# Whole gate and up matrices per transfer, and a reordered routing, in a one-core mixture-of-experts block

### What does this kernel compute?

```python
hx = modulate(rmsnorm(x, g_mix), x_sh1, x_sc1)          # x: 256 x 1024, f32
hc = modulate(rmsnorm(ctx, g_mix), c_sh1, c_sc1)
# combined projection, pooling mixer, bidirectional SSM with the context's final state
x = x + x_g1 * (concat([pool_x, ssm_x]) @ w_out)
hx2 = modulate(rmsnorm(x, g_ffn), x_sh2, x_sc2)         # h * (1 + scale) + shift
eidx, gate = route(hx2, w_router, b_router)             # 32 experts, best group of 8, top 2
def expert(xb, e):                                      # w_gate, w_up: 1024 x 512, w_down: 512 x 1024
    return (silu(xb @ w_gate[e]) * (xb @ w_up[e])) @ w_down[e]
x = x + x_g2 * (sum of the two chosen experts, weighted)
out = rmsnorm(x, g_final)
```

### What does the change do?

- `gu_whole` fetches each of gate and up by one transfer of 2 MB, 16 KB a row, when both halves of a buffer are free. It serves experts 2 and 3 of round one and every expert of the later rounds but the last round's 2 and 3. TensorE waits for both transfers ahead of k chunk 0.
- The last round's expert 3 has its second half in two quarters (`gu_quarters`), and the last round's second scatter stands ahead of `gate_up` 3, not behind the transposes.
- The experts' shift is added by ScalarE where it takes the gathered tokens out of PSUM (two instructions in place of one), not by VectorE to all token rows; the row broadcast is 1024 wide, not 2048, and is issued later.
- The bias of the second modulation third is added on VectorE, in place of four matmuls and ScalarE's copy; its load stands later.
- The residual of the first 128 tokens is put into PSUM by TensorE (identity), not by ScalarE.

```diff
+        def gu_whole(eng, b, e):
+            for dst, src, done in ((Wg, w_gate, 0), (Wu, w_up, 1)):
+                eng.dma_start(dst[b].rearrange("p k f -> p (k f)"),
+                              src[0, e].rearrange("(p k) f -> p (k f)", k=KD)).then_inc(S(f"gu_in{b}{done}"), 16)
+        def gu_quarters(eng, b, e):
+            for c, done in ((4, f"gu_in{b}1"), (6, "gu_early")):
+                at = slice(F * c, F * c + 2 * F)
+                for dst, src in ((Wg, w_gate), (Wu, w_up)):
+                    eng.dma_start(dst[b].rearrange("p k f -> p (k f)")[:, at],
+                                  src[0, e].rearrange("(p k) f -> p (k f)", k=KD)[:, at]).then_inc(S(done), 16)
...
-            sp.dma_start(ra[:, 6144:8192], row_dram[0:1].broadcast_to([P, 2048])).then_inc(S("g1_in"), 16)
+                    sp.dma_start(g1b, row_dram[0:1, 0:D].broadcast_to([P, D])).then_inc(S("g1_in"), 16)
...
             def second_two(i):
                 for b in range(2):
-                    for half in range(2):
-                        sp.wait_ge(S("gu_half"), 8 * i + 2 * b + half + 1)
-                        gu_load(sp, b, (4 * i + 2 + b) % NE, half)
+                    sp.wait_ge(S("gu_half"), 8 * i + 2 * b + 2)
+                    gu_whole(sp, b, (4 * i + 2 + b) % NE)
...
             def next_two(i):
                 for b in range(2):
-                    for half in range(2):
-                        sp.wait_ge(S("gu_half"), 8 * i + 4 + 2 * b + half + 1)
-                        gu_load(sp, b, (4 * i + 4 + b) % NE, half)
+                    sp.wait_ge(S("gu_half"), 8 * i + 4 + 2 * b + 2)
+                    gu_whole(sp, b, (4 * i + 4 + b) % NE)
...
-            second_two(last_four)
+            last_two(last_four)
...
-                if k == 0:
+                if k == 0 and r == 0:
                     pe.wait_ge(S("bmod_in"), 16)
...
+            for n in range(2):
+                mm = pe.matmul(ps[:, n, :], ident, x2[:, n // 2, 512 * (n % 2):512 * (n % 2) + 512], start=True, stop=False,
+                               skip_group_check=True)
...
+                    elif whole and k == 0:
+                        for half in range(2):
+                            pe.wait_ge(S(f"gu_in{b}{half}"), 32 * i + 64 + 16 * (j // 2))
...
-                gate_up(i, 3)
+                if last:
+                    scatter(1)
+                gate_up(i, 3, False, last, 3 in whole)
                 turn_hidden(i, 2)
                 turn_hidden(i, 3)
-                if not first:
+                if not (first or last):
                     scatter(1)
...
-            four(0, False, True)
+            four(0, False, True, ())
...
+            four(1, False, False, (2, 3))
+            with pe.Fori(2, last_four) as i:
                 four(i, False)
-            four(last_four, True)
+            four(last_four, True, False, (0, 1))
...
-            for t in range(NT):
-                act.copy(ps[:, 2 * t:2 * t + 2, :].rearrange("p a n -> p (a n)"), x2[:, t, :]).then_inc(S("outs_started"), 1)
+            act.copy(ps[:, 2:4, :].rearrange("p a n -> p (a n)"), x2[:, 1, :]).then_inc(S("outs_act"), 1)
...
-                act.copy(xm[:, 2 * r:2 * r + 2], ps[:, GATHER[r], :].rearrange("p (k e s) -> p k e s", k=2, e=4)).then_inc(S("xm_ready"), 1)
+                for k in (2 * r, 2 * r + 1):
+                    mm = act.activation(xm[:, k], ps[:, GATHER[r], 256 * (k % 2):256 * (k % 2) + 256].rearrange("p (e s) -> p e s", e=4),
+                                        ACT.Identity, bias=sh2c[:, k:k + 1])
+                mm.then_inc(S("xm_ready"), 1)
...
+            tt(modrow[:, 1, :], modrow[:, 1, :], ps[:, 6, :], ALU.add).then_inc(S("modrow"), 1)
...
-                dve.scalar_tensor_tensor(h2P[:, t, ks].rearrange("p k q -> p q k"), hn[t].rearrange("p (q k) -> p q k", k=KD)[:, :, ks],
-                                         rstd2[:, t:t + 1], sh2b.rearrange("p (q k) -> p q k", k=KD)[:, :, ks],
-                                         ALU.mult, ALU.add).then_inc(S("h2_rows"), 1)
+                dve.tensor_scalar(h2P[:, t, ks].rearrange("p k q -> p q k"), hn[t].rearrange("p (q k) -> p q k", k=KD)[:, :, ks],
+                                  rstd2[:, t:t + 1], None, ALU.mult).then_inc(S("h2_rows"), 1)
```

More of the change, by code:

```diff
@@ L170, in hybrid_block @@
         g1b = ra[:, 6144:7168]
-        sh2b = ra[:, 7168:8192]
         gffb = ra[:, 4096:5120]
@@ L288, in _ @@
             sp.dma_start(vt[:, :], columns).then_inc(S("vec_in"), 16)
-            sp.dma_start(modrow[0:97:32], b_mod_rows.rearrange("j (r n) -> j r n", r=3)).then_inc(S("bmod_in"), 16)
             sp.dma_start(cst[:, :], consts).then_inc(S("cst_in"), 16)
@@ L296, in _ @@
             sp.dma_start(BC, ssm_bc).then_inc(S("bc_in"), 16)
+            sp.wait_ge(S("consts_set"), 3)
+            sp.dma_start(modrow[0:97:32], b_mod_rows.rearrange("j (r n) -> j r n", r=3)).then_inc(S("bmod_in"), 16)
             for k in range(KD):
@@ L345, in _ @@
             last_third(3, 0)
-            sp.wait_ge(S("mod1_row"), 16)
-            sp.dma_start(ra[:, 6144:8192], row_dram[0:1].broadcast_to([P, 2048])).then_inc(S("g1_in"), 16)
-            sp.dma_start(sh2c, row_dram[0, D:2 * D].rearrange("(p k) -> p k", k=KD)).then_inc(S("sh2c_in"), 16)
             sp.wait_ge(S("pool_mm"), 2)
@@ L354, in _ @@
                 last_third(j, 1)
+                if j == 0:
+                    sp.wait_ge(S("mod1_row"), 16)
+                    sp.dma_start(g1b, row_dram[0:1, 0:D].broadcast_to([P, D])).then_inc(S("g1_in"), 16)
+                    sp.dma_start(sh2c, row_dram[0, D:2 * D].rearrange("(p k) -> p k", k=KD)).then_inc(S("sh2c_in"), 16)
             sp.wait_ge(S("y_mm"), 1)
@@ L380, in _ @@
             early_load(sp, 1, w_up)
-            sp.wait_ge(S("outs_started"), NT)
+            sp.wait_ge(S("outs_started"), 1)
+            sp.wait_ge(S("outs_act"), 1)
             sp.wait_ge(S("ss2_ready"), NT)
@@ L389, in second_two, with last_two @@
                 for b in range(2):
+                    sp.wait_ge(S("gu_half"), 8 * i + 2 * b + 2)
+                    gu_whole(sp, b, (4 * i + 2 + b) % NE)
+            def last_two(i):
+                for b in range(2):
                     for half in range(2):
                         sp.wait_ge(S("gu_half"), 8 * i + 2 * b + half + 1)
-                        gu_load(sp, b, (4 * i + 2 + b) % NE, half)
+                        if b == 1 and half == 1:
+                            gu_quarters(sp, b, (4 * i + 2 + b) % NE)
+                        else:
+                            gu_load(sp, b, (4 * i + 2 + b) % NE, half)
             def downs(i, half):
@@ L565, in mod_chunk @@
                     mm = pe.matmul(ps[32 * j:32 * j + 32, bank, :], silc[:, k, :], w[:, 512 * j:512 * j + 512],
-                                   start=False, stop=(k == KD - 1))
+                                   start=(r == 1 and k == 0), stop=(k == KD - 1))
                 mm.then_inc(S("mod_used"), 1)
@@ L885, in _ @@
             gate_product().then_inc(S("gate_mm"), 1)
+            for n in range(2):
+                mm = pe.matmul(ps[:, n, :], ident, x2[:, n // 2, 512 * (n % 2):512 * (n % 2) + 512], start=True, stop=False,
+                               skip_group_check=True)
+            mm.then_inc(S("outs_started"), 1)
             pe.wait_ge(S("score"), 1)
@@ L915, in _, with gate_up @@
             gather(1)
-            def gate_up(i, j, early_half=False):
+            def gate_up(i, j, early_half=False, last=False, whole=False):
                 b = j % 2
@@ L926, in gate_up @@
                         pe.sem_inc(S("gu_in00"), 32)
-                    elif k % 4 == 0:
+                    elif whole and k == 0:
+                        for half in range(2):
+                            pe.wait_ge(S(f"gu_in{b}{half}"), 32 * i + 64 + 16 * (j // 2))
+                    elif last and k % 4 == 0:
+                        pe.wait_ge(S(f"gu_in{b}{k // 4}"), 32 * i + 96)
+                    elif not whole and k % 4 == 0:
                         pe.wait_ge(S(f"gu_in{b}{k // 4}"), 64 * i + 32 * (j // 2) + 32)
+                    if last and j == 3 and k == 6:
+                        pe.wait_ge(S("gu_early"), 64)
                     if j == 0 and k == 0:
@@ L992, in down, with four @@
                             mm.then_inc(S("down_mm"), 1)
-            def four(i, last, first=False):
-                gate_up(i, 0)
-                gate_up(i, 1)
+            def four(i, last, first=False, whole=range(4)):
+                gate_up(i, 0, whole=0 in whole)
+                gate_up(i, 1, whole=1 in whole)
                 turn_hidden(i, 0)
-                gate_up(i, 2, first)
+                gate_up(i, 2, first, last, 2 in whole)
                 turn_hidden(i, 1)
@@ L1015, in four @@
                         gather(r)
-            four(0, False, True)
-            pe.wait_ge(S("outs_started"), NT)
+            four(0, False, True, ())
```

(10 more changed lines are left out.)

### What does the profiler show before the change?

How to read it: one execution, slowest core, us unless ns; L and a number is a source line. 1 busy time by engine, 2 the same in 40 slices (tenths; PEclk the granted TensorE clock), 3 DMA queues, 4 the chain that set the end, 5 groups by cost and what they waited for, 6 DMA issues and landing times.

```text
span 637.0 us, 9413 instructions
## 1 busy us (share of the span) xinstructions
PE 577.5 (91%) x3798; PEld 244.4 (38%) x3798; DVE 198.2 (31%) x435; ACT 137.2 (22%) x240; POOL 52.6 (8%) x103
## 2 busy tenths in 40 slices
PE   1999999999698997999999899979969997999996
PEld 0455564566442342333334233323423342334331
DVE  7998699969800020010002001000200020010003
ACT  8661351041312120101112020201110111102112
POOL 3895000012000000000000000000000000000001
PEclk9999999999799999999999899989998998999999
DMA  8996387999999899999999999999999999999992
GB/s 330 420 399 265 111 335 269 387 412 419 422 420 421 322 424 422 421 422 389 425 422 422 421 423 422 422 421 423 422 422 421 422 422 422 422 423 417 418 401 82
DMA packets 43498, 246.94 MB, mean 388 GB/s; under 512 B 4664, under 2 KB 7368, under 8 KB 17616
## 3 DMA queue, kind: packets, MB, share of 16 engines
q1 hardware_dynamic: 41960, 243.93, 93.7%
q10 hardware_dynamic: 1160, 1.59, 0.7%
q0 software_dynamic: 352, 1.07, 0.5%
HBM read 244.46 MB, written 2.11 MB: 387 GB/s over the span
## 4 chain that ended last, share of the span: by engine, by line
PE 68%; DMA 23%; DVE 3%; ACT 3%; issue 1%; SPq 1%; POOL 0%; POOLq 0%; DVEq 0%
PE ps L935 24%; DMA wts<-in_w_up 19%; PE ps L986 17%; PE ps L902 5%; DMA wts<-in_w_mod 4%; PE ps L670 4%; PE ps L908 2%; PE ps L683 2%; PE ps L769 2%; PE ps L565 2%; ACT ra L1222 1%; PE ps L703 1%; PE ps L951 1%; PE ps L824 1%; DVE rc L1282 1%
## 5 line engine op out<-in xcount | busy, mean ns | idle before, releaser
L935 PE MATMUL ps<-wts,ra 128*64 128x512 f32 x504 | 234.0, 616 | 25.4 <-DMA wts<-in_w_up 25.4
L936 PE MATMUL ps<-wts,ra 128*64 128x512 f32 x504 | 234.0, 616 | 0.0
L935 PEld LDWEIGHTS ps<-wts,ra 128*64 128x64 f32 x504 | 67.9, 141 | 170.4 <-issue 132.4
L986 PE MATMUL ps<-wts,ra 128*32 128x512 f32 x512 | 111.6, 593 | 0.7 <-DVE ra L1282 0.7
L986 PE MATMUL ps<-rc,ra 128*32 128x512 f32 x512 | 111.6, 593 | 0.0
L1282 DVE TENSOR_TENSOR ra<-ra,ps 128x256 f32<-128x256 f32 x32 | 13.5, 421 | 261.3 <-ACT ra L1228 261.3
L1222 ACT COPY ra<-ps 128x512 f32<-128x512 f32 x32 | 33.5, 1048 | 219.1 <-PE ps L936 219.1
L936 PEld LDWEIGHTS ps<-wts,ra 128*64 128x64 f32 x504 | 67.9, 141 | 0.0
L986 PEld LDWEIGHTS ps<-wts,ra 128*32 128x32 f32 x512 | 29.1, 110 | 74.1 <-issue 73.1
L1282 DVE TENSOR_TENSOR cb<-ps,ra 128x512 f32<-128x512 f32 x32 | 22.1, 692 | 102.7 <-PE ps L986 102.7
L1217 ACT COPY ra<-ps 128x512 f32<-128x512 f32 x32 | 18.8, 586 | 146.2 <-PE ps L902 146.2
(11 more groups left out here) (241 smaller groups left out, 523.5 us busy)
## 6 DMA issues: line engine op xcount, KB each, us to landing
wts<-in_w_up SPq DMA_DIRECT2D x63, 1024.0 KB, 16.7
wts<-in_w_gate SPq DMA_DIRECT2D x63, 1024.0 KB, 15.2
rc<-in_w_down SPq DMA_DIRECT2D x28, 1024.0 KB, 21.1
wts<-in_w_down SPq DMA_DIRECT2D x28, 1024.0 KB, 17.2
wts<-in_w_mod SPq DMA_DIRECT2D x17, 1024.0 KB, 13.8
r<-in_w_mod SPq DMA_DIRECT2D x5, 1024.0 KB, 10.4
wts<-in_w_out SPq DMA_DIRECT2D x2, 2048.0 KB, 11.4
wts<-in_w_down SPq DMA_DIRECT2D x6, 512.0 KB, 16.7
```

The lines of the kernel that those rows point to most:

```text
L935: pe.matmul(ps[0:64, 4 + b, :], st, gate_k, start=(k == 0), stop=(k == KD - 1))
L936: mm = pe.matmul(ps[64:128, 4 + b, :], st, up_k, start=(k == 0), stop=(k == KD - 1))
L986: mm = pe.matmul(ps[32 * j:32 * j + 32, BANKS[n], :], hid[:, j, f, SLOTS * t:SLOTS * t + SLOTS], Wd[j][:, f, 512 * h:512 * h + 512], start ...
```

### How fast was the old version?

| | |
|---|---|
| time, median of 3 runs | 639.44 us (636.99 to 640.97) |
| profiled execution: its time, its span | 638.94 us, 637.0 us |
| TensorE matmul busy | 577.5 us (91%) |
| VectorE, ScalarE, GpSimd busy | 198.2, 137.2, 52.6 us |
| mean granted TensorE clock | 0.978 of full |
| DMA packets, bytes, mean rate | 43498, 246.94 MB, 388 GB/s |

### What was expected?

From about 112 us the kernel was taken as bound by DMA transfers (424 GB/s at full share), at the end by TensorE; 639.4 - 8.4 of gains + 7 of loss gave 638 us, between 631 and 645.

### Did it help?

Run time went up by 4.0%.

The changed kernel takes 665.03 us, the median of its runs (661.71 to 666.81), against 639.13 us before in the same comparison: 25.9 us more, a ratio of 1.040 (95% interval 1.0345 to 1.0456). The profiled execution has a span of 662.0 us, 25.0 us more than before.

A forecast was written before the change was run, and what follows sets the result against it.

The forecast's parts named there:

- 8.4 us of gains: Whole kernel: 3.8 us from 16 KB rows, 1.2 from the smaller row broadcast, some 2.9 at the end, at most 0.5 elsewhere.
- 7 us of loss: Rounds one and two: DMA queue dry for about 8 us, of which 1 was lost before, so 7 us lost for good.
- The bias on VectorE and the lighter routing: Before the expert rounds: together a gain of at most 0.5 us, since transfers are saturated over that stretch.
- The queue that runs dry in round two: First reload waits for gather and second half, until 298.9 us with the delay, not 290.0; 7 us lost for good.
- the late start: Round one, expert 3: TensorE starts only when the whole expert is in, at 263.2 us, and ends 3.5 us later.
- The loop from an expert's release over its reload to the next release: Later rounds: release, whole reload (20 us plus start-up of 2) and next release take about 58 us against 59 of transfers.
- the strongest way to a slower kernel: Slow-clock matmuls make the loop 1.5 us longer than transfers in five rounds: 646 us; slower by over 1% had chance 0.12.
- At the end of the kernel TensorE sets the time: After the last gate and up data: a quarter instead of a half and an earlier scatter save 3.4 us, some 2.9 left.
- 16 KB rows: an estimated 431 GB/s: Gate and up loads of 24 whole experts: 431 GB/s from a 10 ns cost per row, 1.6% less time, 3.8 us gained.

### Why was the prediction wrong?

I predicted 638 us, between 631 and 645, from 8.4 us of gains and 7 us of loss. It was 665. The main cause of the slowdown is double. Fetching each gate and up matrix whole, with 16 KB rows, costs 15.1 us (653.6 us with that alone, 638.5 without), where the sum had a loss of 7 us and a gain of 3.8 us. Adding the second modulation third's bias on VectorE costs some 10 us (665.0 us for the whole change, 654.7 with the bias alone put back), where the sum had a gain of at most 0.5. With both put back, all else in the change makes no difference that can be measured (639.05 against 638.25 us).

- **"The bias on VectorE and the lighter routing give at most 0.5 us, since transfers are saturated over that stretch."** This is the step that failed first. I counted the four matmuls saved, and not what stands ahead of the addition in VectorE's program: the SSM scan. The sums were ready at 107.3 us, VectorE came to them at 116.7, ScalarE was blocked behind them for 11.2 us, its next piece of work being the copy that TensorE needs, and TensorE stood for 8.9 us. Transfers were saturated in the kernel before (408 GB/s over 112 to 160 us) because the TensorE products that loads wait for came in time; in the changed kernel they moved 343. Saturation bounds what an earlier TensorE can gain, not what a later one can lose. With the bias alone put back they ran at 416 GB/s over 120 to 160 us, where the changed kernel had 333.
- **The queue that runs dry in round two: "7 us lost for good".** The mechanism was right, and its size nearly so. With the whole fetch alone the queue fell to 46 GB/s between 294 and 300 us, at the place and time forecast, since the first reload of round two waits for a whole expert and a gather. Over 260 to 300 us it moved 322 GB/s against 408 before: 3.4 MB, an estimated 8 us at 422 GB/s. But TensorE's rounds one to three took 16.2 us longer than before (183.7 against 167.5 us), and the dry queue is only about half of that. The step that failed is the late start, that TensorE begins an expert only when its last byte is in: the sum had it once, as 3.5 us in round one, and at nothing in the later rounds, "as all later rounds are bound by transfers". With release by halves and only that late start, the kernel took 10.3 us more.
- **The loop from an expert's release over its reload to the next release, "about 58 us against 59 of transfers", and as the strongest way to a slower kernel, slow-clock matmuls after a wait.** The sum went by 58 us and left the slow matmuls to a chance of 0.12; they happened, and they are worth 4.0 of the 15.1 us. In the kernel with the whole fetch alone, rounds three to six took 60.5 us on average. The bare loop comes out as forecast: in round three, from the end of expert 0 to the landing of its buffer's reload 12.7 us, and the 45.1 us of TensorE's bare round of 52.5 us that it had not done meanwhile, make 57.8 us. The trace has 61.0 from one such release to the next. TensorE was idle for 5.4 us of the reload, and its next seven pairs of matmuls took 0.85 us, not 0.43, some 3.0 us in all: the granted clock was 0.50 over 371.3 to 377.3 us, the lower of its two levels (1.2 and 2.4 GHz). With five matmuls on constants put into that wait the pairs were back at 0.43 us, rounds four to six at 59 us, and the kernel at 649.6 in place of 653.6 us. The Trainium skill, TensorE: Matmul & The Clock Gate, section "What's actually happening", says that the throttled clock is the default and activity releases it; by that rule matmuls after an idle stretch start slow, and the trace agrees, with 0.85 against 0.43 us a pair. For the reload, DMA: Bandwidth & Descriptors of the Trainium skill, section "Anatomy of one DMA — SWDGE (gpsimd) path", gives a fixed 2.0 us besides bytes at 436 GB/s on GpSimd's path; an estimate by that page for the 4.19 MB is 11.6 us. The trace has, on the hardware queue, 12.2 us from the issue of the second of its two transfers to the landing.
- **At the end of the kernel TensorE sets the time, so that fetching the last half in quarters and scattering earlier "leave some 2.9" us of gain.** Wrong. The chain of before names a transfer as what released TensorE at 605.6 us, and I took that as 3.5 us of work hanging on a landing. The idle time beside it tells the truth: in its whole last round (from 573 us) the kernel before waited 0.8 us for gate and up data in all (us in total, times, longest):

```profile
PE ps L935 <- DMA wts<-in_w_up: 0.8, 2, 0.4
```

  A finer last transfer can save no more than that, and a scatter moved from behind an expert to ahead of it is still TensorE's work. With the bias and the fetch by halves put back and the quarters and the earlier scatter kept, the kernel was no faster (639.05 against 638.25 us). The same fact made late starts dear: with release by halves and only the start on whole matrices, the kernel took 10.3 us more, not the 3 to 4 I then expected, as TensorE's lateness goes straight to the end.
- **16 KB rows: an estimated 431 GB/s, worth 3.8 us.** The rate was near (up to 434 GB/s, over 330 to 340 us with the whole fetch alone), the gain was not, since the rounds were no longer bound by the transfers: over 420 to 540 us the whole fetch moved 419 GB/s, the halves of before 422. The Trainium skill, Perfetto Trace Analysis, section "DMA Optimizations", has both sides: that larger transfers saturate HBM bandwidth better, and that "Splitting DMAs into smaller chunks may allow some to start sooner." Here both hold: 434 against 422 GB/s where data flow, and 15.1 us lost by releasing and starting later.

The two ends of the whole fetch, releasing a buffer only when both halves are used (643.2 us, 4.7 more, with 8 KB rows and a start by halves) and starting only when both halves are in (648.8 us, 10.3 more, with release by halves), add up to its whole cost. That sum has the gain of the longer rows on neither side, so how much of it was realised stays open. So does how the 10.3 us of late start divide between transfers (an estimated 4 us over 260 to 300 us), the half expert left after each landing, and the clock: that kernel was not run with the wait filled. The bias on VectorE was put back in the changed kernel, but not tried alone on the kernel before, so that its some 10 us are shown only beside the whole fetch.

### What carries over to other kernels?

With two buffers, write the loop down before making a transfer larger: last use, the whole reload with its start-up, the use, and all of the other work up to the next last use, at the clock that follows a wait. If it comes within a us or two of the transfers' own time, keep the finer grain; here 3% of rate did not pay for it.

An instruction moved to another engine is priced by where it stands in that engine's order, and by who waits behind it in the order of the engine that now has to wait: 0.7 us of addition cost some 10 us here.

A releaser in the chain of waits is worth the idle time beside it, no more: look at the waits of that stretch before counting a saving there.

### What did the runs show of the hardware?

- Rate by row length, on queues at full share: 411 GB/s with 4 KB, 422 to 424 with 8 KB, 424 to 434 in stretches with 16 KB rows among them. A fixed 10 ns per row, an estimate from 411 and 424 GB/s, gave 431 for 16 KB.
- With each matrix fetched whole, TensorE idle for 5.1 us came back with nearly four pairs at half speed in round four, and idle for 5.4 us with seven in round three; with the wait filled, idle for 1.0 us, with none.
- Also with each matrix fetched whole: a reload of 4.19 MB issued when the queue was about to run dry landed 12.0 to 12.3 us after the issue of its second transfer, in rounds two to six.
